# Sharing a conv's shifted SBUF copies between the SP and the Pool queue in a fused decoder layer

**Trace summary.** One profiled execution on the slowest core, in us unless ns is written; L12 is line 12 of the kernel. 1 busy time (PEld: TensorE's weight loads), 2 busy tenths in 40 slices (PEclk: granted clock), 3 DMA queues, 4 the chain that ended last, 5 costly groups with the idle time before them and its releaser, 6 DMA issues.

```text
span 1549.6 us, 24689 instructions; the slowest of 8 cores (1541.3 to 1549.6 us)
## 1 busy us (share of the span) xinstructions
PE 1493.4 (96%) x9180; PEld 789.2 (51%) x9180; DVE 551.3 (36%) x1126; ACT 325.0 (21%) x749; POOL 62.0 (4%) x70
## 2 busy tenths in 40 slices
PE   5999999998999899999999999999999999999997
PEld 2544555554444466544456654446664445665443
DVE  3622677675474722212222222112222112222117
ACT  3632222221544521100011110001110001111222
POOL 1010000000000000000000000000000000000000
PEclk9999999999999999999999999999999999999999
DMA  9887375665845357846544454346534654465336
GB/s 227 184 136 76 67 104 84 118 107 124 279 86 80 41 65 100 117 80 133 81 69 55 66 85 68 55 60 83 77 55 59 85 74 56 56 86 77 55 55 244
DMA packets 113844, 147.50 MB, mean 95 GB/s; under 512 B 4289, under 2 KB 94145, under 8 KB 111841
## 3 DMA queue, kind: packets, MB, share of 16 engines
q0 software_dynamic: 94544, 93.95, 44.8%
q1 hardware_dynamic: 19186, 51.98, 11.7%
HBM read 215.61 MB, written 15.99 MB: 149 GB/s over the span
## 4 chain that ended last, share of the span: by engine, by line
PE 88%; DMA 5%; DVE 2%; issue 2%; SPq 1%; ACT 1%; DVEq 0%; POOL 0%; ACTq 0%; POOLq 0%
PE pb L608 32%; PE pb L591 30%; PE pb L574 7%; PE pb L385 6%; PE pb L412 4%; PE pb L424 4%; DMA W<-w_up 2%; DMA W<-w_in 1%; SPq L1256 1%; PE pb L450 1%; DMA MT<-UT 1%; PE sc L468 1%; PE pb L364 1%; PE sc L364 0%; DMA xs<-xin 0%
## 5 line engine op out<-in xcount | busy, mean ns | idle before, releaser
L591 PE MATMUL pb<-xT,W 128*128 128x384 bf16 x3072 | 500.3, 326 | 1.9 <-DMA W<-w_up 1.7
L608 PE MATMUL pb<-W,AT 128*128 128x512 bf16 x2304 | 497.9, 379 | 0.0
L591 PEld LDWEIGHTS pb<-xT,W 128*128 128x128 bf16 x3072 | 300.4, 98 | 200.9 <-issue 2.4
L608 PEld LDWEIGHTS pb<-W,AT 128*128 128x128 bf16 x2304 | 225.4, 98 | 271.4
L831 ACT ACTIVATE rtmp<-pb 128x384 f32<-128x384 f32 x192 | 94.3, 491 | 776.4 <-PE pb L591 776.4
L1173 DVE TENSOR_TENSOR AT<-rtmp 128x384 bf16<-128x384 f32 x192 | 107.2, 558 | 393.0 <-ACT rtmp L831 393.0
L1184 DVE TENSOR_TENSOR h<-h,pb 128x512 f32<-128x512 f32 x144 | 99.1, 688 | 377.4 <-PE pb L608 377.4
L385 PE MATMUL pb<-W,xT 128*128 128x512 bf16 x448 | 105.6, 390 | 5.8 <-DMA W<-w_in 5.8
L412 PE MATMUL pb<-xT,W 128*128 128x384 bf16 (+1 forms) x384 | 71.8, 342 | 0.9 <-ACT QT L716 0.9
L385 PEld LDWEIGHTS pb<-W,xT 128*128 128x128 bf16 x448 | 43.6, 100 | 56.1 <-issue 12.3
L674 ACT ACTIVATE sqscr<-h 128x512 bf16<-128x512 f32 x72 | 45.3, 630 | 115.8 <-DVE h L1184 84.7
(11 more groups left out here) (141 smaller groups left out, 778.9 us busy)
## 6 DMA issues: line engine op xcount, KB each, us to landing
W<-w_up POOLq DMA_DIRECT2D x16, 2048.0 KB, 21.2
W<-w_down POOLq DMA_DIRECT2D x16, 2048.0 KB, 17.2
MT<-UT SPq DMA_DIRECT2D x128, 104.0 KB, 2.6
xs<-xin SPq DMA_DIRECT2D x10, 1024.0 KB, 9.3
W<-w_in POOLq DMA_DIRECT2D x8, 1024.0 KB, 18.7
W<-w_out POOLq DMA_DIRECT2D x4, 2048.0 KB, 17.6
y<-h SPq DMA_DIRECT2D x8, 1024.0 KB, 4.5
h<-xin SPq DMA_DIRECT2D x3, 2304.0 KB, 16.9
```

The costliest lines, as they stand in the source:

```text
L591: ins = e.matmul(PB[n % 4][:, 0:384], W[tile % 2][:, kc, fc * 128:(fc + 1) * 128], xT2[:, kc, tg * 384:(tg + 1) * 384], start=(kc == 0), s ...
L608: ins = e.matmul(PB[6 + k][:], AT[:, c, (b - 1) * 128:b * 128], W[tile % 2][:, c, :], start=(c == 0), stop=(c == 15))
```

**Old kernel.**

| what | before |
|---|---|
| time, median of 3 runs (lowest to highest) | 1549.54 us (1548.17 to 1550.1) |
| the profiled execution | 1551.13 us, span 1549.6 us on its slowest core |
| spans of the eight cores | 1541.3 to 1549.6 us |
| PE busy | 1493.4 us, 96% of the span |
| DVE, ACT, POOL busy | 551.3, 325.0, 62.0 us |
| chain that ended last | PE 88%, DMA 5%, DVE 2%, issue 2%, SPq 1%, ACT 1% |
| middle stage on that core | about 150 to 400 us of the span |
| DMAs MT<-UT | 128 of 104 KB, issued by SP, median 2.6 us to landing |

**Task.**

```python
z = rms_norm(h, g) @ w_in;  q, k, v, a, b = split(z)
u = a * sigmoid(b)                                  # 1024 channels
y = depthwise_conv(u_hist, w_dw, width=31) + b_dw   # causal, per channel
conv = silu(layer_norm(y))
h = h + concat(attn, conv) @ w_out
h = h + relu(rms_norm(h) @ w_up)**2 @ w_down
```

**Patch.** The four copies of each of the channel blocks q = 2 and 3 are issued by Pool, with a semaphore of their own (`d_mp`); SP keeps q = 0 and 1. All that waited for sixteen copies of a group on `d_m` now waits for eight on each semaphore. Pool's program in the middle stage becomes a loop over the groups: copies of group c, then, after odd groups, the next weight tile (5 to 8), then the history rows of group c + 2. Weight tiles 5, 6 and 7, 8 are so issued behind the copies of groups 1, 3, 5 and 7.

```diff
 def pe_conv(e, c, g):
-            e.wait_ge(d_m, 256 * (c + 1))
+            e.wait_ge(d_m, 128 * (c + 1))
+            e.wait_ge(d_mp, 128 * (c + 1))
...
 def act_ln(e, tg, q):
-                    e.wait_ge(d_m, 2048)
+                    e.wait_ge(d_m, 1024)
+                    e.wait_ge(d_mp, 1024)
...
 def dve_u(e, c, tg):
             if tg == 0 and c >= 2:
-                e.wait_ge(d_m, 256 * (c - 1))
+                e.wait_ge(d_m, 128 * (c - 1))
+                e.wait_ge(d_mp, 128 * (c - 1))
...
         def pool_hist(e, c):
             if c >= 2:
-                e.wait_ge(d_m, 256 * (c - 1))
+                e.wait_ge(d_m, 128 * (c - 1))
+                e.wait_ge(d_mp, 128 * (c - 1))
             e.dma_start(out=UT[c % 2][:, 1056:1056 + HW], in_=stT[:, c, :]).then_inc(d_hist[c % 2], 16)
+
+        def pool_shift(e, c):
+            e.wait_ge(s_u, 3 * c + 3)
+            if c >= 1:
+                e.wait_ge(s_cm, 3 * c)
+            for q in range(2, 4):
+                for a_ in range(4):
+                    e.dma_start(out=MT[32 * a_:32 * a_ + 32, q, :],
+                                in_=UT[c % 2][32 * q:32 * q + 32, 2 + a_:1666 + a_]).then_inc(d_mp, 16)
...
 def pool_program(e):
             pool_load_w(e, 3)
             pool_load_w(e, 4)
-            for c in range(2, 8):
-                pool_hist(e, c)
-                if c in (2, 4):
-                    pool_load_w(e, 5 + (c - 2) // 2)
-            for t in range(7, len(wtiles)):
+            for c in range(8):
+                pool_shift(e, c)
+                if c % 2 == 1:
+                    pool_load_w(e, 5 + c // 2)
+                if c < 6:
+                    pool_hist(e, c + 2)
+            for t in range(9, len(wtiles)):
                 pool_load_w(e, t)
...
 def sp_shift(e, c):
-            for q in range(4):
+            for q in range(2):
                 for a_ in range(4):
                     e.dma_start(out=MT[32 * a_:32 * a_ + 32, q, :],
                                 in_=UT[c % 2][32 * q:32 * q + 32, 2 + a_:1666 + a_]).then_inc(d_m, 16)
```

More of the change, by code:

```diff
@@ L196, in build_nc @@
         d_m = sem("d_m")
+        d_mp = sem("d_mp")
         s_diag = sem("s_diag")
```

**Effect.** About level: a run takes 0.23% more time than it did.

The changed kernel is slower: 1553.10 us as the median of 11 runs (1551.26 to 1554.69) against 1549.54 us for the kernel before, measured beside it (1547.93 to 1551.24). The ratio is 1.0023 with a 95% interval of 1.0014 to 1.0031. The profiled execution took 1554.19 us.

What follows compares the result with a forecast made beforehand. PE was taken to set the middle stage's end, each conv waiting for sixteen copies. 1.2 + 3.2 us of waits and part of 1.5 us gave about 5 us off 1549.5: 1545.0 us, between 1540.5 and 1550.5.

Steps and rivals of the forecast that it cites:

- the copies of a group land sooner, by 3 to 5 us: Middle stage: with eight issues on SP and eight on Pool, a group's sixteen shifted copies are down 3 to 5 us earlier.
- the 3.2 us of waiting for the last copies: PE idle time ahead of the last channel group's conv, waiting for MT to land; all 3.2 us expected back.
- The later weight tiles are needed tens of microseconds afterwards, so moving them costs nothing: Weight tiles issued behind the copies in the middle stage: claimed to cost nothing, as their readers come much later.
- part of the 1.5 us: Last group's conv: 64 wide matmuls at 507 ns instead of 380 cost 1.5 us more; part expected back.
- the 1.2 us of waiting in the groups before the last: PE idle time waiting for MT to land in the groups before the last; all 1.2 us expected back.
- The strongest: Pool issues near 2 us or copies queued behind a tile: each conv waits 1 to 2 us, about 1558 us; slower 0.13.
- The milder one: Residual's loads, issued earlier by SP, slow Pool's last copies, so only 1.2 us come back; no chance of its own.

**Why the prediction was wrong.**

The forecast was 1545.0 us, between 1540.5 and 1550.5 us; the kernel took 1553.1 us, 3.6 us more than before.

The main cause is that the change issues one weight tile of 2 MB about 7 us later, and lets SP start the first load of the residual h 5 us sooner, so that the two are in flight together: PE waits 3.9 us for h in the mean of the cores, and on seven of the eight it runs on at a low clock behind that wait. With that tile held until the first column group of h had landed, and the copies still shared with Pool, no core waited for h, the mean time over the cores from the start of the last channel group's conv to the first matmul of the MLP fell from 150.4 to 144.3 us, and the kernel took 1547.4 us against 1553.1. The kernel before with only this tile issued late, and all copies on SP, took 1555.5 us against 1549.9, a ratio of 1.0037 (1.0023 to 1.0050).

1. **That the copies of a group land sooner, by 3 to 5 us: right.** Eight issues on Pool take 498 ns each, on SP 595. On core 4 a group takes 9.1 to 11.6 us from its first issue to its last landing instead of 12.4 to 19.0, 4.8 us less in the mean of the eight groups; the last copy is issued at 377.7 us of the span instead of 383.4, and no core waits for a copy. The time from the first output tile to the start of the last conv is 8.5 us in the mean of the cores instead of 11.4. The gain was put somewhat high: the 3.2 us of waiting for the last copies were those of the slowest core, and the mean of the cores was 2.1 us.

2. **"The later weight tiles are needed tens of microseconds afterwards, so moving them costs nothing": the step that failed.** It put this term of the sum at nothing. The tile's own deadline was judged rightly: even when it landed at 415.7 us nothing waited for it. What the step left out is whom a moved transfer meets. In the kernel before it was issued at 370.6 us and down by 390.7, the last copies took up to 8.2 us because of it (2.2 to 3.0 us with the tile held and nothing split), and h's first load, issued at 384.1 us, had the DMA engines almost to itself from 389.5 us on and landed in 10.1 us, 3.4 us before PE was through with the last conv. In the changed kernel the tile starts at 377.5 us and h's load at 379.0; the load takes 16.1 us, and the last conv, now early, leaves PE with nothing to do for 2.6 to 5.0 us, 3.9 in the mean of the cores.

3. **Why the load is slowed so much shows in the queues.** From 388 to 398 us on core 4 the two queues move 504 packets each, 1.03 and 1.00 MB, but Pool's take 69.4% of the engines' time and SP's 33.5%. That is 0.22 us of an engine for a packet of the weight tile (0.694 x 16 x 10 us / 504) and 0.106 us for one of h. A packet of a weight tile costs that much alone too: from 334 to 344 us of the kernel before, almost only such packets are under way, 768 of them in 105.5% of the engines' time, 0.22 us each. With the engines nearly to themselves the loads of h moved 3.28 MB in the same ten microseconds before. So h, sharing the engines with this tile, got a third of its rate, not half. The Trainium skill, "DMA: Bandwidth & Descriptors", section "Queues, rings and completion order", says that a DMA engine takes turns between queues packet by packet; the trace agrees, with 504 packets from each.

4. **That part of the 1.5 us comes back which the low clock cost the last conv: it came back and was paid again elsewhere.** The last conv's wide matmuls on core 4 ran at 380 ns instead of 507. Before, only four of the eight cores had the slow conv (5.6 to 5.8 us from its first matmul to the end, against 4.1 on the others); after, all take 4.1 us, and the mean gain is 0.8 us. But PE's idle time moved behind the conv, and the clock went down there: on seven of eight cores the first two output tiles after the wait for h (16 matmuls) took 5.0 to 6.5 us, against 3.6 before. On core 4 the granted clock is 0.66 from 395 to 400 us, where it was 0.85 before, while PE's work there falls from 5.00 to 3.65 us of 5; the lower of its two levels, 1.2 GHz, was held for part of that stretch after the 4 us of idle time. With the tile held it is 1.00 from 385 us on.

5. **That the 1.2 us of waiting in the groups before the last come back: hardly seen.** The copies of these groups are no longer late, but from the start of the first group's conv to the end of the seventh's the cores take 183.3 us in the mean against 183.0, and 182.8 against 183.0 by the median; one core shows 3.0 us of idle time there to which the profile gives no cause. With only the last group put back as before the kernel took 1549.3 us, a ratio of 0.9998 (0.9989 to 1.0006), so the split of the seven groups before it is worth nothing that can be measured.

6. **The rivals as named.** The strongest was that Pool's issues cost about 2 us each, or that its copies queue behind a weight tile: they cost 0.5 us, and the last conv did not wait. The milder one was that the residual's loads, now earlier, slow Pool's last copies: no core waited for these copies, and it was the tile behind them that slowed the loads. The forecast had the right transfers in the right place, and the wrong victim.

The sum by the cores' means: 2.9 us gained up to the start of the last conv and 5.2 us lost from there to the MLP, 2.3 us in all. Of the 5.2 us, 3.9 are the wait for h, 1.6 the first two output tiles behind it and 0.6 the rest of the output projection, less the 0.8 that the conv gains. So the wait only takes back what the sooner conv had brought (2.9 and 0.8 us); that the kernel is slower than before, and not the same, comes from the 2.2 us behind the wait. The 1.6 go with the low clock of item 4. The 0.6 go with a granted clock of 0.81 for some microseconds on half of the cores (from 408 to 413 us on cores 4 and 5, from 414 to 419 us on cores 6 and 7), which no other profiled execution of this case shows behind the last conv; whether the change causes it is open. The time is that of the slowest core, and its median grew by 3.6 us.

That Pool shares the issuing did not decide it. With the tile held, the kernel with all copies on SP took 1545.9 us (0.9975, interval 0.9965 to 0.9985), and its last copies landed in 2.2 to 3.0 us; with half of them on Pool it took 1547.4. The Trainium skill, "DMA: Bandwidth & Descriptors", section "Issuing engines are not separate DMA queues", says that DMAs of all issuing engines run on the same 16 DMA engines, and that issuing from several saves issue time only. These two runs agree.

**What to carry to other kernels.**

When a change moves a large transfer, ask two questions: by when its own reader needs it, and which transfers it will now share the DMA engines with; the second decided here. Where a small or urgent load and a large, patient one become ready together, let the patient one wait on a semaphore of the urgent one: in this kernel that alone was worth 4 us (1545.9 against 1549.9), and the change to the issuing engines on top of it brought nothing (1547.4). And when a wait is taken away, look at what ends next behind it: here the next input was due in the same microseconds.

**What was not expected of the hardware.**

Two queues that moved equal numbers of packets did not share the DMA engines' time equally: packets of about 2 KB from Pool's queue, which turns float32 weights into bf16 on the way, took 0.22 us of an engine, and those of SP's queue 0.106 us, so that the share of time was 69.4% to 33.5%. A weight tile's packets took 0.22 us alone as well (768 in 105.5% of ten microseconds); why a packet of the one costs twice as much, no run here tells. And issuing a copy of 104 KB from Pool was cheaper than from SP, 498 against 595 ns by the median on core 4, and steadier, 539 against 2643 ns at most.
